# Moving steps of three statistics chains between VectorE and GpSimd, and halving the last store, in an eight-core decoder layer

## The chip, the cores and the metric

The kernel runs on all 8 cores of one Trainium2 chip. Each core computes one sequence of the batch (4096 tokens by 1024 columns), with the same program and no exchange between cores. The time is the device time in microseconds of the slowest core; a kernel's figure is the median of its runs. The engines of a core are TensorE (PE in the profile, its weight loads PEld), VectorE (DVE), ScalarE (ACT), GpSimd (POOL) and SyncE (SP), which issues most of the DMAs.

## What is computed

One decoder layer: an adaptive RMSNorm, one input projection, two groups of heads side by side (8 heads of latent attention, 4 heads of retention), one output projection, and a SwiGLU feed-forward layer. Both sub-layers end in an RMSNorm with a gate, added to the residual.

```python
h = rmsnorm(x, pre_norm_mix) * (1 + sc1) + sh1
z = h @ w_in
cq, ckv, kpe, rq, rk, rv, rg = split(z)
y_mla = rmsnorm(mla_group(cq, ckv, kpe, ...), mla_out_norm)
y_ret = retention_group(rq, rk, rv, rg, ...)      # ends in a group norm per head, times silu(rg)
mix = concatenate([y_mla, y_ret]) @ w_out
x = x + g1 * rmsnorm(mix, post_norm_mix)
h = rmsnorm(x, pre_norm_ffn) * (1 + sc2) + sh2
f = (silu(h @ w_gate) * (h @ w_up)) @ w_down
x = x + g2 * rmsnorm(f, post_norm_ffn)
```

## The kernel before

The 4096 tokens are worked in 8 blocks of 512, and each of these in 4 tiles of 128 tokens (`j` from 0 to 3). There are three stages.

The first stage projects the inputs (`z_part`), transposes the latents (`latents`) and does the retention group (`retention`). For every tile, `retention` collects the mean and variance of the four heads with `bn_stats` and `bn_aggr` on VectorE. Then GpSimd adds an epsilon to the variance (`gs<-ba,smallc` in the trace) and raises it to the power -0.5 (`gs<-gs,mhalf`), VectorE makes the negative mean term with one `scalar_tensor_tensor` (`gs<-ba,gs`), and ScalarE normalises the heads out of PSUM into `yn`. GpSimd multiplies `yn` by the gate and SP stores it to HBM (`yg_scr<-yn`).

The second stage is attention, from the last block to the first. Between its matmuls it puts "fill" work: the next queries and keys, and the output projection of the block before (`outproj`, whose `proj` makes one tile). `proj` runs 16 matmuls into two PSUM banks, takes `bn_stats` of each bank and `bn_aggr` into `bag[0:2]` (mean and variance). VectorE then makes mean squared plus variance (`bag<-bag`), GpSimd adds `e2` (`bag<-bag,e`; `e2` is the epsilon of the attention norm, made once per block by `stats`) and takes the power -0.5 (`bag<-bag,mhalf`). VectorE multiplies both banks by that and by a gate (`mixt<-bank,bag,G1b`), GpSimd adds the residual (`xt<-xt,mixt`), and SP stores the tile. In the three shortest blocks (`s < 3`), VectorE also multiplies the tiles on the diagonal of the attention scores by a triangular mask (`PT<-PT,trib`).

The third stage is the feed-forward layer: per block, 22 times `gate_up`, then four tiles of the down projection. A tile is 44 matmuls into two PSUM banks. ScalarE squares each bank and sums the squares (`t<-bank`, with an instruction that reads the accumulator after it). GpSimd adds the two sums (`st<-st`), adds epsilon (a `tensor_scalar`, `st<-st` of L595) and takes the power (`st<-st,mhalf`). VectorE multiplies the two halves of 512 columns by it and by the gate (`t<-bank,st,G2b`), GpSimd adds each half to the residual (`xb<-xb,t`), and SP stores 128 rows by 1024 columns to `out`. The program ends when every store to `out` has landed.

The order of the instructions on each engine isn't the order of the source. `record` writes down all operations with their tiles, and a list scheduler (`_list_schedule`) orders them by a table of durations (`_Fake`): on each engine the operation that is ready and stands earliest in the source goes first. SBUF addresses come from `place`. The kernel is recorded and scheduled four times (`ROUNDS`); each time the times of the schedule go into the next `place`, and the plan with the shortest modelled time is kept. Engines execute their own list in order, and an instruction waits with semaphores for all that it depends on, its own engine included (TensorE on itself excepted).

All element-wise operations go through small helpers, so that a line of the trace is that of the helper: L587 is `act`, L590 `tt` (`tensor_tensor`), L594 and L595 `ts` (`tensor_scalar`), L598 `stt` (`scalar_tensor_tensor`), L603 `cp`, L611 a matmul, L618 a transpose, L581 a DMA.

Of the kernel before, what the change touches and what calls it, by code (L numbers as in the profile page):

```python
# [194 lines left out]
class Sched:  # L195
# [111 lines left out]
        return op  # L307


    def place(self, times=None):  # L310
        for seed in range(200):
            plan = self._place(seed, times)
            if isinstance(plan, list):
                return plan
        if times is not None:
            return None
        raise RuntimeError(plan)
# [242 lines left out]
GAPCAP = 40  # L560
GAPTIME = 5.0
ROUNDS = 4


def bcast(v, dims):
# [6 lines left out]
def record(nc, S, dr, arena, psum):  # L572
# [16 lines left out]
    def tt(eng, out, a, b, op, r, w):  # L589
        return OP(eng, lambda g: g.tensor_tensor(out=out, in0=a, in1=b, op=op), r, w)  # L590
# [424 lines left out]
    def retention(sb, R, j, ro=7):  # L1015
        if True:
            rkT, bd = R["rkT"], rqBD[sb % 2]
            tb = sb * 4 + j
            bk = zbank()
            ub = zbank()  # L1020
            ro = zbank() if ro is None else ro
            RO = PS[ro]
            ROk = PSB[ro]
            mm([(PS[bk][:, i * 256:(i + 1) * 256], rkT.v[:, i * 512 + j * 128:i * 512 + (j + 1) * 128],
                 bd.v[:, j * 512 + i * 256:j * 512 + (i + 1) * 256], True, True, {}) for i in range(2)], [(rkT, j)] + [(bd, (j, e)) for e in range(2)], [PSB[bk]])
            sc = S.buf("scm", 512, BF16)
            tt("dve", sc.v, PS[bk], Dm.v, ALU.mult, [PSB[bk], Dm], [sc])
            rv = R["rv", j]
            rqk = R["rqk", j]
            lst = []  # L1030
            for h in range(4):
                kwa = dict(tile_position=(0, 64)) if h % 2 else {}
                lst.append((PS[ub][(h % 2) * 64:(h % 2) * 64 + 64, (h // 2) * 128:(h // 2 + 1) * 128], rqk.v[:, 256 + h * 64:256 + (h + 1) * 64],
                            rv.v[:, h * 128:(h + 1) * 128], True, True, kwa))
            mm(lst, [rqk, rv], [PSB[ub]])
            lst = []
            for h in range(4):
                lst.append((RO[:, h * 128:(h + 1) * 128], bd.v[:, j * 512 + h * 128:j * 512 + (h + 1) * 128],
                            Sbf.v[:, (h // 2) * 128:(h // 2 + 1) * 128], True, False, {}))
                lst.append((RO[:, h * 128:(h + 1) * 128], sc.v[:, h * 128:(h + 1) * 128], rv.v[:, h * 128:(h + 1) * 128],  # L1040
                            False, True, {}))
            mm(lst, [(bd, (j, e)) for e in range(2)] + [Sbf, sc, rv], [ROk])
            for i in range(2):
                stt(Sf.v[:, i * 128:(i + 1) * 128], Sf.v[:, i * 128:(i + 1) * 128], sm("dec", i), PS[ub][:, i * 128:(i + 1) * 128], ALU.mult, ALU.add,
                    [PSB[ub], (Sf, i), smallc], [(Sf, i)])
            cp("pool", Sbf.v, Sf.v, [Sf], [Sbf])
            bs = S.buf("bs", 24)
            ba = S.buf("ba", 8)
            gs = S.buf("gs", 8)
            for h in range(4):  # L1050
                OP("dve", lambda g: g.bn_stats(out=bs.v[:, h * 6:(h + 1) * 6], in_=RO[:, h * 128:(h + 1) * 128]), [ROk], [(bs, h)])
            for h in range(4):
                OP("dve", lambda g: g.bn_aggr(out=ba.v[:, h * 2:(h + 1) * 2], in_=bs.v[:, h * 6:(h + 1) * 6]), [(bs, h)], [(ba, h)])
            bav = ba.v.rearrange("p (h t) -> p t h", t=2)
            tt("pool", gs.v[:, 0:4], bav[:, 1], sm("epw"), ALU.add, [ba, smallc], [(gs, 0)])
            tt("pool", gs.v[:, 0:4], gs.v[:, 0:4], mhalf.v, ALU.pow, [(gs, 0), mhalf], [(gs, 0)])
            stt(gs.v[:, 4:8], bav[:, 0], -1.0, gs.v[:, 0:4], ALU.mult, ALU.mult, [ba, (gs, 0)], [(gs, 1)])
            yn = S.buf("yn", 512)
            for h in range(4):
                act(yn.v[:, h * 128:(h + 1) * 128], RO[:, h * 128:(h + 1) * 128], AF.Identity, [ROk, gs], [(yn, h)],  # L1060
                    scale=gs.v[:, h:h + 1], bias=gs.v[:, 4 + h:5 + h])
            tt("pool", yn.v, yn.v, R["sg", j].v, ALU.mult, [yn, R["sg", j]], [yn])
            dma("sp", dr["yg"][tb * 128:(tb + 1) * 128, :], yn.v, r=[yn], w=[(ygD, tb)])
# [183 lines left out]
    def outproj(s, ym):  # L1247
# [18 lines left out]
        def block(j):  # L1266
            tb = s * 4 + j

            def pre():
                yg = S.buf("yg", 512)  # L1270
                dma("sp", yg.v, dr["yg"][tb * 128:(tb + 1) * 128, :], r=[(ygD, tb)], w=[yg])
                yb = S.buf("ygb", 512, BF16)
                ts("dve", yb.v, yg.v, box["sv"].v[:, j:j + 1], ALU.mult, None, None, [yg, box["sv"]], [yb])
                xt = rg["xt3"]()
                dma("sp", xt.v, dr["x"][tb * 128:(tb + 1) * 128, :], w=[xt])
                bk = fbank()
                tr([(PSbf[bk][:, c * 128:(c + 1) * 128], yb.v[:, c * 128:(c + 1) * 128]) for c in range(4)], [yb, identb], [PSB[bk]])
                yT = S.buf("yT", 512, BF16)
                cp("dve", yT.v, PSbf[bk][:, 0:512], [PSB[bk]], [yT])
                box[j] = (yT, xt)  # L1280

            def proj():
                yT, xt = box[j]
                bks = [fbank(), fbank()]
                bst = rg["bst"]()
                bag = rg["bag"]()
                for hf in range(2):
                    one_by_one([(PS[bks[hf]], ym.v[:, c * 512 + j * 128:c * 512 + (j + 1) * 128] if c < 4 else yT.v[:, (c - 4) * 128:(c - 3) * 128],
                                 Wo[c // 2].v[:, c % 2 * D + hf * 512:c % 2 * D + (hf + 1) * 512], c == 0, c == 7, {}) for c in range(8)],
                               [ym, yT] + Wo, [PSB[bks[hf]]])  # L1290
                    OP("dve", lambda g: g.bn_stats(out=bst.v[:, hf * 6:(hf + 1) * 6], in_=PS[bks[hf]]), [PSB[bks[hf]]], [(bst, hf)])  # L1291
                OP("dve", lambda g: g.bn_aggr(out=bag.v[:, 0:2], in_=bst.v), [bst], [(bag, 0)])  # L1292
                stt(bag.v[:, 2:3], bag.v[:, 0:1], bag.v[:, 0:1], bag.v[:, 1:2], ALU.mult, ALU.add, [(bag, 0)], [(bag, 1)])
                e2 = box["e2"]
                tt("pool", bag.v[:, 3:4], bag.v[:, 2:3], e2.v[:, j:j + 1], ALU.add, [(bag, 1), e2], [(bag, 2)])
                tt("pool", bag.v[:, 3:4], bag.v[:, 3:4], mhalf.v[:, 0:1], ALU.pow, [(bag, 2), mhalf], [(bag, 2)])
                for hf in range(2):
                    t_ = rg["mixt"]()
                    stt(t_.v, PS[bks[hf]], bag.v[:, 3:4], G1b.v[:, hf * 512:(hf + 1) * 512], ALU.mult, ALU.mult,
                        [PSB[bks[hf]], (bag, 2), G1b], [t_])  # L1300
                    tt("pool", xt.v[:, hf * 512:(hf + 1) * 512], xt.v[:, hf * 512:(hf + 1) * 512], t_.v, ALU.add,
                       [(xt, hf), t_], [(xt, hf)])
                dma("sp", dr["x1"][tb * 128:(tb + 1) * 128, :], xt.v, r=[xt], w=[(x1D, tb)])
            return pre, proj
# [228 lines left out]
    for si, s in enumerate(order):  # L1533
# [5 lines left out]
        for j in range(4):  # L1539
# [6 lines left out]
            for hf in range(2):  # L1546
                for g_ in range(6):
# [3 lines left out]
                         g_ + q == 0, g_ * 4 + q == NJ - 1, {}) for q in range(n)], [(h1T[g_], q) for q in range(n)] + [W], [PSB[fb[hf]]])  # L1551
                act(t_.v[:, hf * 512:(hf + 1) * 512], PS[fb[hf]], AF.Square, [PSB[fb[hf]]], [(t_, hf), (st, hf)], scale=1.0 / 32.0,
                    accum_out=st.v[:, hf:hf + 1])
            tt("pool", st.v[:, 2:3], st.v[:, 0:1], st.v[:, 1:2], ALU.add, [(st, 0), (st, 1)], [(st, 2)])
            ts("pool", st.v[:, 2:3], st.v[:, 2:3], EPS, ALU.add, 1.0, ALU.mult, [(st, 2)], [(st, 2)])
            tt("pool", st.v[:, 2:3], st.v[:, 2:3], mhalf.v[:, 0:1], ALU.pow, [(st, 2), mhalf], [(st, 2)])
            for hf in range(2):
                hs = slice(hf * 512, (hf + 1) * 512)
                stt(t_.v[:, hs], PS[fb[hf]], st.v[:, 2:3], G2b.v[:, hs], ALU.mult, ALU.mult, [PSB[fb[hf]], (st, 2), G2b], [(t_, hf)])
                tt("pool", xt.v[:, hs], xt.v[:, hs], t_.v[:, hs], ALU.add, [(xt, hf), (t_, hf)], [(xt, hf)])  # L1560
            dma("sp", dr["out"][tb * 128:(tb + 1) * 128, :], xt.v, r=[xt], w=[(outD, tb)])
        h2T = nxt
    OP("sp", lambda g: None, r=[outD])

# [1 line left out]
def build_nc():  # L1566
# [37 lines left out]
    with contextlib.ExitStack() as ctx:  # L1604
# [4 lines left out]
        S0 = Sched()  # L1609
        record(nc, S0, dr, arena, psum)  # L1610
        plan, best = S0.place(), None
        for _ in range(ROUNDS):
            S = Sched(plan)
            S.views = True
            record(nc, S, dr, arena, psum)
            S.schedule()
            if best is None or S.model_time < best[0]:
                best = (S.model_time, plan)
            plan = S0.place(S.times()) or best[1]
        S = Sched(best[1])  # L1620
        record(nc, S, dr, arena, psum)
        with nc.Block() as block:
# [105 lines left out]
```

How the kernel before makes its waits and increments, by code:

```python
    def then_inc(self, *a, **kw):  # L175
        return self
# [359 lines left out]
        def run(e, engobj):  # L536
            for op in self.ops[e]:
                for d in op.waits:
                    if d.is_dma:
                        n = NSEM[d.eng]
                        engobj.wait_ge(dsem[d.eng][d.dma_i % n], 16 * (d.dma_i // n + 1))
                    else:
                        engobj.wait_ge(esem[d.eng], d.count)
                ins = op.emit(engobj)
                if op.is_dma:
                    ins.then_inc(dsem[e][op.dma_i % NSEM[e]], 16)
                elif op.marked:
                    if ins is None:
                        ins = engobj.nop()
                    ins.then_inc(esem[e], 1)
```

## Time and profile before

| what | value |
|---|---|
| median of the runs | 2063.44 us (lowest 2057.67) |
| the profiled execution | 2055.5 us |
| its span on the slowest core (core 6) | 2053.8 us (the cores: 2042.5 to 2053.8) |
| busy share of PE, ACT, DVE, POOL | 93%, 50%, 43%, 32% |
| TensorE's mean granted clock, core 6 | 0.986 |

The profile is one execution. Its span runs from the first to the last instruction of the slowest core, and 1.7 us lie around it. The busy share of an engine is an average over stages with different limits: what an edit is worth is read from the stage in which it lies, and there from the wait that ends last.

### The profile page before, as it was taken

Reading aid. Unit: us, or ns where it says so; the run is one execution under the profiler, and the core shown is the slowest. Engines: PE = TensorE matmul, PEld = TensorE weight load, DVE = VectorE, ACT = ScalarE, POOL = GpSimd, SP = SyncE. Lnnn points to the kernel's source line nnn. Section 1 sums busy time; section 2 is a strip of 40 time slices with the busy share of each in tenths; the row PEclk is TensorE's granted clock in tenths of the full one; section 3 lists DMA queues with packets and bytes.
Section 4 is the critical chain, followed back from the end, with each engine's and each line's share of the span. In section 5 each row is a group of like instructions: output and inputs, shape, how many; then the busy total and the mean of one; then the engine's idle time right before and its main releaser. Section 6 shows DMA issues by size and latency. Waiting matters only on the chain.

```text
span 2053.8 us, 34093 instructions; the slowest of 8 cores (2042.5 to 2053.8 us)
## 1 busy us (share of the span) xinstructions
PE 1919.5 (93%) x9942; PEld 898.2 (44%) x10080; DVE 878.7 (43%) x1789; ACT 1036.9 (50%) x2076; POOL 658.4 (32%) x967
## 2 busy tenths in 40 slices
PE   1789999879999999999988999999999999999998
PEld 1455555434334444443444444444444444444443
DVE  3566777674333545567666523122121313131121
ACT  4555756559999999887785212121211212121111
POOL 2455666442222424355334423030302111020202
PEclk9999999989999999999999999999999999999999
DMA  9766864351001323333437764040211313040101
GB/s 297 238 138 128 202 168 133 113 158 56 34 13 57 91 57 106 88 101 113 132 113 155 185 150 148 1 134 11 90 54 62 82 45 100 11 134 11 62 6 47
DMA packets 112395, 206.52 MB, mean 101 GB/s; under 512 B 59096, under 2 KB 62168, under 8 KB 107992
## 3 DMA queue, kind: packets, MB, share of 16 engines
q1 hardware_dynamic: 108472, 178.65, 27.9%
q0 software_dynamic: 3744, 25.69, 7.8%
q8 instruction: 88, 1.44, 0.3%
q14 instruction: 91, 0.75, 0.1%
HBM read 166.55 MB, written 48.76 MB: 105 GB/s over the span
## 4 chain that ended last, share of the span: by engine, by line
PE 82%; DMA 5%; SPq 3%; issue 3%; ACT 3%; DVE 2%; POOL 1%; POOLq 0%; DVEq 0%; ACTq 0%
PE bank L611 81%; SPq L581 3%; ACT PT L587 1%; PE bank L618 1%; DMA w1f<-w 1%; DMA Wd<-wd 1%; DMA wstage<-wout 1%; DMA yg_scr<-yn 1%; DMA Wu<-wu 1%; DVE PT L590 0%; SPq L584 0%; DMA ckTb<-ck_scr 0%; DMA kpb<-kp_scr 0%; ACT Np L587 0%; POOL bag L590 0%
## 5 line engine op out<-in xcount | busy, mean ns | idle before, releaser
L587 ACT ACTIVATE PT<-bank 128x512 bf16<-128x512 f32 (+1 forms) x1088 | 555.2, 587 | 53.1 <-PE bank L611 48.9
L611 PE MATMUL bank<-Q,KT 96*128 96x512 bf16 (+3 forms) x1152 | 402.3, 364 | 5.7 <-ACT PT L587 2.9
L611 PE MATMUL bank<-PT,V 128*128 128x512 bf16 (+3 forms) x1114 | 381.1, 361 | 16.9 <-DVE PT L590 7.6
L611 PE MATMUL bank<-h2T,Wg 128*128 128x512 bf16 x1408 | 333.5, 379 | 2.5 <-DVE bag L1292 1.5
L587 ACT ACTIVATE sgt<-bank 128x512 bf16<-128x512 f32 x176 | 104.9, 596 | 457.1 <-PE bank L611 438.6
L611 PE MATMUL bank<-h2T,Wu 128*128 128x512 bf16 x1408 | 332.1, 379 | 2.4 <-DVE mixt L598 1.4
L611 PE MATMUL bank<-Wd,h1T 128*128 128x512 bf16 x1376 | 303.0, 379 | 5.5 <-DMA Wd<-wd 3.8
L590 DVE TENSOR_TENSOR h1T<-bank,sgt 128x512 bf16<-128x512 f32 x176 | 121.5, 691 | 379.5 <-PE bank L611 365.1
L611 PE MATMUL bank<-W,hT 128*128 128x512 bf16 (+2 forms) x1263 | 258.9, 358 | 20.1 <-ACT W L587 7.3
L611 PEld LDWEIGHTS bank<-Wd,h1T 128*128 128x128 bf16 x1408 | 137.6, 98 | 170.3 <-issue 5.0
L611 PEld LDWEIGHTS bank<-PT,V 128*128 128x128 bf16 x1152 | 109.8, 97 | 233.4 <-issue 196.0
L611 PEld LDWEIGHTS bank<-h2T,Wu 128*128 128x128 bf16 x1408 | 137.3, 98 | 168.8 <-issue 4.2
L611 PEld LDWEIGHTS bank<-h2T,Wg 128*128 128x128 bf16 x1408 | 136.9, 98 | 165.8 <-issue 3.8
L590 POOL TENSOR_TENSOR st<-st 128x1 f32<-128x1 f32 x32 | 6.2, 193 | 613.6 <-ACT t L587 613.6
L611 PEld LDWEIGHTS bank<-W,hT 128*128 128x128 bf16 x1280 | 124.3, 100 | 136.2 <-issue 33.8
L587 ACT ACTIVATE t<-bank 128x512 f32<-128x512 f32 x64 | 38.2, 597 | 265.3 <-PE bank L611 250.2
L598 DVE SCALAR_TENSOR_TENSOR t<-bank,st,G2b 128x512 f32<-128x512 f32 x64 | 45.1, 747 | 280.1 <-POOL st L590 280.1
L611 PEld LDWEIGHTS bank<-Q,KT 96*128 96x128 bf16 x1152 | 111.8, 97 | 65.1 <-issue 16.2
L590 POOL TENSOR_TENSOR PT<-PT,trib 128x128 bf16<-128x128 bf16 (+1 forms) x120 | 59.3, 511 | 123.3 <-ACT PT L587 122.6
L590 POOL TENSOR_TENSOR xt<-xt,mixt 128x512 f32<-128x512 f32 x64 | 80.0, 1268 | 34.6 <-DVE mixt L598 24.9
L590 POOL TENSOR_TENSOR xb<-xb,t 128x512 f32<-128x512 f32 x64 | 80.2, 1274 | 33.0 <-DVE t L598 33.0
L1291 DVE BATCH_NORM_STATS2 bst<-bank 128x6 f32<-128x512 f32 x64 | 44.4, 697 | 93.9 <-PE bank L611 93.5
(165 smaller groups left out, 2102.7 us busy)
## 6 DMA issues: line engine op xcount, KB each, us to landing
xt<-x SPq DMA_DIRECT2D x64, 512.0 KB, 4.8
x_scr<-xt SPq DMA_DIRECT2D x32, 512.0 KB, 2.6
xa<-x_scr SPq DMA_DIRECT2D x32, 512.0 KB, 3.6
xb<-x_scr SPq DMA_DIRECT2D x32, 512.0 KB
out<-xb SPq DMA_DIRECT2D x32, 512.0 KB
waf<-w_ada SPq DMA_DIRECT2D x4, 2048.0 KB
wadab<-w_ada POOLq DMA_DIRECT2D x8, 1024.0 KB, 10.8
yg_scr<-yn SPq DMA_DIRECT2D x32, 256.0 KB, 9.0
```

What stands on the lines that cost most here:

```text
L581: return OP(q, lambda g: g.dma_start(out=out, in_=in_), r, w, dma=True)
L587: return OP("act", lambda g: g.activation(out=out, in_=in_, func=func, **kw), r, w)
L590: return OP(eng, lambda g: g.tensor_tensor(out=out, in0=a, in1=b, op=op), r, w)
L598: return OP("dve", lambda g: g.scalar_tensor_tensor(out=out, in0=a, scalar=sc, in1=b, op0=op0, op1=op1), r, w)
L611: x = g.matmul(out, lhsT=l, rhs=rh, start=st, stop=sp, **kw)
L618: x = g.transpose(out=out, in_=i, identity=identb.v)
L1291: OP("dve", lambda g: g.bn_stats(out=bst.v[:, hf * 6:(hf + 1) * 6], in_=PS[bks[hf]]), [PSB[bks[hf]]], [(bst, hf)])
```

## The change

In `retention`, the epsilon is added to the variance by VectorE and no longer by GpSimd. In `proj`, VectorE adds `e2` to the variance first, and then makes mean squared plus that sum; GpSimd is left with the power alone. In the down projection, one GpSimd `tensor_scalar` (whose first scalar is the second sum, taken from SBUF, and the second one epsilon) does the work of two instructions. For the very last tile (last block, `j == 3`), the residual of the second half is added by VectorE and that of the first by GpSimd, and each half of 512 columns has a store of its own. The planner gets a seed that is 0, with which its search starts where it started before; its table sees the changed operations.

```diff
-    def place(self, times=None):
-        for seed in range(200):
+    def place(self, times=None, first=0):
+        for seed in range(first, first + 200):
...
+SEED = 0
...
-            tt("pool", gs.v[:, 0:4], bav[:, 1], sm("epw"), ALU.add, [ba, smallc], [(gs, 0)])
+            tt("dve", gs.v[:, 0:4], bav[:, 1], sm("epw"), ALU.add, [ba, smallc], [(gs, 0)])
             tt("pool", gs.v[:, 0:4], gs.v[:, 0:4], mhalf.v, ALU.pow, [(gs, 0), mhalf], [(gs, 0)])
...
                 OP("dve", lambda g: g.bn_aggr(out=bag.v[:, 0:2], in_=bst.v), [bst], [(bag, 0)])
-                stt(bag.v[:, 2:3], bag.v[:, 0:1], bag.v[:, 0:1], bag.v[:, 1:2], ALU.mult, ALU.add, [(bag, 0)], [(bag, 1)])
                 e2 = box["e2"]
-                tt("pool", bag.v[:, 3:4], bag.v[:, 2:3], e2.v[:, j:j + 1], ALU.add, [(bag, 1), e2], [(bag, 2)])
+                tt("dve", bag.v[:, 2:3], bag.v[:, 1:2], e2.v[:, j:j + 1], ALU.add, [(bag, 0), e2], [(bag, 1)])
+                stt(bag.v[:, 3:4], bag.v[:, 0:1], bag.v[:, 0:1], bag.v[:, 2:3], ALU.mult, ALU.add, [(bag, 0), (bag, 1)], [(bag, 2)])
                 tt("pool", bag.v[:, 3:4], bag.v[:, 3:4], mhalf.v[:, 0:1], ALU.pow, [(bag, 2), mhalf], [(bag, 2)])
...
-            tt("pool", st.v[:, 2:3], st.v[:, 0:1], st.v[:, 1:2], ALU.add, [(st, 0), (st, 1)], [(st, 2)])
-            ts("pool", st.v[:, 2:3], st.v[:, 2:3], EPS, ALU.add, 1.0, ALU.mult, [(st, 2)], [(st, 2)])
+            ts("pool", st.v[:, 2:3], st.v[:, 0:1], st.v[:, 1:2], ALU.add, EPS, ALU.add, [(st, 0), (st, 1)], [(st, 2)])
             tt("pool", st.v[:, 2:3], st.v[:, 2:3], mhalf.v[:, 0:1], ALU.pow, [(st, 2), mhalf], [(st, 2)])
             for hf in range(2):
                 hs = slice(hf * 512, (hf + 1) * 512)
                 stt(t_.v[:, hs], PS[fb[hf]], st.v[:, 2:3], G2b.v[:, hs], ALU.mult, ALU.mult, [PSB[fb[hf]], (st, 2), G2b], [(t_, hf)])
-                tt("pool", xt.v[:, hs], xt.v[:, hs], t_.v[:, hs], ALU.add, [(xt, hf), (t_, hf)], [(xt, hf)])
-            dma("sp", dr["out"][tb * 128:(tb + 1) * 128, :], xt.v, r=[xt], w=[(outD, tb)])
+                end = si == NSB - 1 and j == 3
+                tt("dve" if end and hf else "pool", xt.v[:, hs], xt.v[:, hs], t_.v[:, hs], ALU.add, [(xt, hf), (t_, hf)], [(xt, hf)])
+                if end:
+                    dma("sp", dr["out"][tb * 128:(tb + 1) * 128, hs], xt.v[:, hs], r=[(xt, hf)], w=[(outD, (tb, hf))])
+            if not end:
+                dma("sp", dr["out"][tb * 128:(tb + 1) * 128, :], xt.v, r=[xt], w=[(outD, tb)])
...
-        for _ in range(ROUNDS):
+        for k in range(ROUNDS):
...
-            plan = S0.place(S.times()) or best[1]
+            plan = S0.place(S.times(), SEED * (k + 1)) or best[1]
```

## Rows read from the trace of the kernel before

**Rows 1.** The head line of the page, for the slowest core.

```profile
span 2053.8 us, 34093 instructions; the slowest of 8 cores (2042.5 to 2053.8 us)
```

**Rows 2.** The chain of waits that ended last, as shares of the span by engine.

```profile
PE 82%; DMA 5%; SPq 3%; issue 3%; ACT 3%; DVE 2%; POOL 1%; POOLq 0%; DVEq 0%; ACTq 0%
```

**Rows 3.** Busy time by stretch: stretch, length, busy us and instructions (PE, PEld, DVE, ACT, POOL), clock, DMA.

```profile
77.00:200.00 123.00, 110.64 (x763) 60.14 (x774) 78.06 (x250) 70.43 (x157) 63.61 (x102) 0.92 0.62 149
...
345.00:480.00 135.00, 109.19 (x609) 53.04 (x617) 94.14 (x238) 79.79 (x175) 60.17 (x82) 0.91 0.44 132
...
900.00:1235.00 335.00, 306.44 (x1596) 141.62 (x1623) 194.93 (x354) 194.35 (x351) 142.06 (x180) 0.99 0.52 136
1235.00:2045.00 810.00, 807.91 (x3721) 366.77 (x3749) 181.31 (x286) 157.38 (x320) 124.49 (x200) 1.00 0.20 62
```

**Rows 4.** Waits of TensorE from 0 to 480 us: total, times, longest.

```profile
PE bank L611 <- DVE gs L598: 3.2, 1, 3.2
```

**Rows 5.** Waits of TensorE from 480 to 1260 us.

```profile
PE bank L611 <- DVE mixt L598: 1.9, 3, 1.0
PE bank L611 <- DVE bag L1292: 1.9, 2, 1.5
```

**Rows 6.** Instructions in order of time from 2044 us: start, length, instruction, idle before.

```profile
2045.09 0.19 ACT L587 ACTIVATION_READ_ACCUMULATOR t<-bank 128x1 f32 x1
2045.42 0.19 POOL L590 TENSOR_TENSOR st<-st 128x1 f32<-128x1 f32 x1 [4.46 <-ACT t L587]
2045.77 0.19 POOL L595 TENSOR_SCALAR st<-st 128x1 f32<-128x1 f32 x1 [0.16 <-POOL st L590]
2046.11 0.55 POOL L590 TENSOR_TENSOR st<-st,mhalf 128x1 f32<-128x1 f32 x1
2046.77 1.41 DVE L598 SCALAR_TENSOR_TENSOR t<-bank,st,G2b 128x512 f32<-128x512 f32 x2 [7.84 <-POOL st L590]
2047.72 2.48 POOL L590 TENSOR_TENSOR xb<-xb,t 128x512 f32<-128x512 f32 x2 [1.06 <-DVE t L598]
2050.33 0.33 SPq L581 DMA_DIRECT2D out<-xb  x1
```

**Rows 7.** The same view from 2050.2 us: the second of the two additions by itself.

```profile
2048.94 1.26 POOL L590 TENSOR_TENSOR xb<-xb,t 128x512 f32<-128x512 f32 x1
```

**Rows 8.** Busy time by stretch around the last store; the last two numbers are DMA's.

```profile
2051.00:2052.00 1.00, 0.00 (x0) 0.00 (x0) 0.00 (x0) 0.00 (x0) 0.00 (x0) 0.50 0.87 356
2052.00:2053.00 1.00, 0.00 (x0) 0.00 (x0) 0.00 (x0) 0.00 (x0) 0.00 (x0) 0.50 0.43 168
```

**Rows 9.** Instructions of the tile `bag`: shortest, median and longest in ns.

```profile
L598 DVE SCALAR_TENSOR_TENSOR bag<-bag x32: 218/219/1055, 620.9 to 1205.7; 128x1 f32<-128x1 f32 x32
L590 POOL TENSOR_TENSOR bag<-bag,e x32: 179/190/620, 621.4 to 1206.2; 128x1 f32<-128x1 f32 x32
```

**Rows 10.** Instructions of the tile `gs`, in the same form.

```profile
L590 POOL TENSOR_TENSOR gs<-ba,smallc x32: 197/202/290, 102.6 to 454.6; 128x4 f32<-128x4 f32 x32
L598 DVE SCALAR_TENSOR_TENSOR gs<-ba,gs x32: 140/156/974, 104.1 to 456.5; 128x4 f32<-128x4 f32 x32
```

**Rows 11.** Instructions in order of time, at 958 and at 969 us.

```profile
958.87 2.70 DVE L590 TENSOR_TENSOR PT<-PT,trib 128x128 bf16<-128x128 bf16 x3
958.88 2.54 POOL L590 TENSOR_TENSOR xt<-xt,mixt 128x512 f32<-128x512 f32 x2
...
960.43 0.32 PE L611 MATMUL bank<-PT,V 128*128 128x384 bf16 x1 [0.76 <-DVE PT L590]
...
969.06 0.55 DVE L590 TENSOR_TENSOR PT<-PT,trib 128x128 bf16<-128x128 bf16 x3
```

**Rows 12.** Groups by line, shapes apart: busy us, mean ns, then idle before and releaser.

```profile
L595 POOL TENSOR_SCALAR Wo<-wstage,ogh 128x512 bf16<-128x512 f32 x16 | 11.9, 752 | 22.5 <-DMA wstage<-wout 14.3 <-ACT PT L587 5.7 <-DVE gs L598 1.9
...
L598 DVE SCALAR_TENSOR_TENSOR bag<-bag 128x1 f32<-128x1 f32 x32 | 8.2, 256 | 3.0 <-DVE bag L1292 0.2
...
L590 DVE TENSOR_TENSOR tturn<-tturn,twhole 128x1536 f32<-128x1536 f32 x1 | 1.8, 1758 | 0.1
```

## The prediction

> **What bounds the kernel now.** I read the head of the page first, then the chain of waits, then the busy time by stretch. The reader should see that the chain runs through TensorE for 82% of the span [rows 1, 2]: an edit on another engine counts only where TensorE waits for it, or where TensorE has stopped. The stretches say where that is [rows 3]. In the feed-forward stage, 1235 to 2045 us, TensorE is busy for 807.9 of 810 us; nothing on another engine is late there. TensorE does stand idle in three stretches: 12.4 us of 77 to 200, 25.8 of 345 to 480 and 28.6 of 900 to 1235, together 66.8 us. At the very end it has finished, and the last tile's chain alone sets the time: squares, sums, power, products, additions, store [rows 6].
>
> **The retention chain (32 tiles).** Removed: a GpSimd addition of 0.20 us [rows 10]. On GpSimd, one such step after another costs 0.35 us from start to start (2045.42 to 2045.77 in rows 6), so that is what leaves the chain. Added: a VectorE addition on the same four columns. The nearest row is the `scalar_tensor_tensor` on them, 0.16 us at the median [rows 10]; with a wait on its own engine I bound it by 0.16 and 0.35 us. The chain gets shorter by 0 to 0.19 us, GpSimd is relieved of 32 x 0.20 = 6.4 us, and VectorE gets 32 x 0.16 = 5.1 us more. Engine changes stay the same in number, since the power remains on GpSimd. In the whole stage TensorE waits once for the end of this chain, 3.2 us [rows 4]: at most 0.2 us can come of that. Behind the added instruction on VectorE stand the rotations and casts of the next tile, which hold PSUM banks; the list scheduler puts them around it. I take 0.
>
> **The output-projection chain (32 tiles).** Removed: a GpSimd addition of 0.19 us [rows 9], again 0.35 us of chain. Added: one VectorE addition on one column, between the 0.22 us of the neighbouring step [rows 9] and 0.35 us. The step with the mean squared only moves behind it. The chain is shorter by 0 to 0.13 us. TensorE waits five times for what comes out of these steps, 3.8 us in all [rows 5], so at most 5 x 0.13 = 0.7 us is to be had. VectorE now waits for `e2` where GpSimd did; `e2` is made a whole tile of matmuls earlier, so I cost that at nothing; were it late, the masks and the PSUM copies of attention would queue behind it. I take 0 here too.
>
> **What both moves expose.** The new VectorE additions read two operands from SBUF. Rows 11 show what this can cost: three mask products, also with two SBUF operands, take 2.70 us beside two GpSimd additions that span 2.54 us, and 0.55 us a little later; TensorE idles 0.76 us behind one of them. The existing step on `bag` shows the same thing: 219 ns at the median, 1055 ns at worst [rows 9], 256 ns in the mean [rows 12]. So the mean cost of being held is 37 ns, and the worst 0.84 us. For 64 new steps that makes 64 x 0.037 = 2.4 us of VectorE time, and 64 x 0.84 = 54 us as the far end; TensorE feels only the part that it waits for. The other end is a gain of 0.2 + 0.7 = 0.9 us from the two shorter chains. Between -0.9 and +2.4 us I take 0: the lower row, the mean, is what 32 existing steps of this kind actually paid, and most of it lies in stretches in which TensorE doesn't wait.
>
> The Trainium skill, "SBUF — State Buffer", section "Who interferes with whom", states a rule that speaks against this change: a VectorE instruction with two SBUF inputs contends with a GpSimd instruction that reads SBUF, and whichever comes second is blocked until the other has finished. Rows 11 agree with it, 2.70 against 0.55 us. By it the two engines that finish the last tile would not work side by side; the next part works the end out both ways.
>
> **The last tile.** Before [rows 6 to 8]: GpSimd's sum starts at 2045.42, its epsilon step at 2045.77, the power at 2046.11, the products at 2046.77. The two additions run from 2047.72 and from 2048.94, the second until 2050.20. SP issues at 2050.33. The transfer fills 0.87 us of the next full microsecond and 0.43 of the one after: 1.30 us, from about 2051.13 (0.80 after the issue) to 2052.43. The span ends 1.37 us later.
>
> After: one GpSimd step falls away, so the power starts at 2045.77 and the products at 2046.42 (0.35 earlier); they end at 2047.83. GpSimd adds the first half from 2047.37 until about 2048.6. VectorE's addition has no row of its own size; a third of the 1536-column subtraction is 0.59 us [rows 12], and half of the product pair 0.71 us [rows 6]; I take 0.65. If VectorE runs freely, it is done at 2048.55; if it is held until GpSimd ends, at 2049.25. The first store is issued at 2048.75 and moves its half, 0.65 us, from 2049.55 to 2050.2. The second one is issued at 2049.1 (free) or 2049.4 (held). Free, its data wait for those of the first half and end at 2050.85; held, they run from 2050.2 to 2050.85. Either way the span ends 1.37 later, at 2052.2: 1.6 us gained, and the holding is hidden behind the first half's transfer. Of the 1.6, 0.35 is the removed step and the rest is the second addition, less what the second issue costs.
>
> Bounds. The new `tensor_scalar` takes a scalar from SBUF; at 128x1 no row shows that. With an immediate it is 0.19 us [rows 6]; the nearest row with a scalar from SBUF is 0.75 us at 512 columns [rows 12]. I take 0.2, since the new one has a single column; the far end takes 0.55 off the gain. If stores of half rows took as long as that of whole rows, 1.30 us each, the end would be 2049.55 + 2.6 + 1.37 = 2053.5, a gain of 0.3. If both halves finished in a shorter time than I assume, 2.0. So the tail gives 0.3 to 2.0 us; I take 1.6.
>
> In the other 31 tiles, the step taken from GpSimd (31 x 0.34 = 10.5 us) is hidden by the next matmuls: TensorE loses 2.1 of 810 us there [rows 3]. Were that cover gone, the 10.5 us would be a gain.
>
> **The sum.** 2055.5 - 1.6 = 2053.9 us for the profiled execution (span 2052.2). The median before, 2063.44, lies 7.9 above that execution and the lowest run 2.2 above it; all three average 2058.9. Less 1.6, the average gives 2057.3 and the median 2061.8; I put the forecast between, at 2060.
>
> **Rivals.**
> (a) The planner orders anew. The table of durations sees an operation leave GpSimd and others arrive on VectorE in each of 64 chains, and the times of one round decide the SBUF addresses of the next. Order and addresses can thus change anywhere, and with them which transfer waits for which buffer. For it: the 66.8 us of idle time lie just where loads and weights meet the work. Against it: the shortest of four plans is kept, and 93% of the span is matmuls that remain. If a fifth of that idle time goes or comes, it is 13 us: 2047 or 2073. The cores of one execution already differ by 11.3 us with the same program [rows 1].
> (b) Slower, through the holding of VectorE by GpSimd. The place is 900 to 1235 us, where VectorE's masks feed TensorE directly and GpSimd's residual additions run in pairs of 2.5 us [rows 11]. The price is up to 0.84 us for each held step. It decides from the point at which TensorE loses more than 1.6 us through it, that is two fully held steps, or 25 ns for each of the 64. With one in eight held and waited for: 8 x 0.84 - 1.6 = +5.1 us, 2065.
> (c) The halves don't run side by side. For it rows 11, against it nothing; but it gives the same end to 0.1 us, as worked out above, and so belongs to the forecast.
>
> **How the numbers follow.** The forecast, within a few us of 2060, gets 0.55; (a) for the better 0.16, (a) for the worse 0.20; (b) 0.09. The range takes in both ends of (a) from the two bases: 2057.3 - 13 = 2044 and 2061.8 + 13 = 2075. A measurement of this kernel can tell about 2%, 41 us, from no change. No term here reaches that; only a plan that removes, or adds again, more than half of the idle time could, which I give 0.02 and 0.03 out of (a). That leaves 0.95 for no difference that counts.
>
> **What would show it.** In the tail after: one GpSimd `tensor_scalar` ahead of the power, 0.35 us less between the accumulator's reading and the products; a VectorE addition that lasts well over 0.65 us or starts as GpSimd's ends (held); two issues by SP 0.33 to 0.65 us apart; 7.1 us from the last accumulator reading to the end of the span in place of 8.7. The stretch 1235 to 2045 should keep its length. Median lengths of the added VectorE steps of 0.15 to 0.25 us, with a few near 1 us, and no more TensorE waits on `gs`, `bag` or `PT` than now, would bear out the zeros. The prediction is wrong if TensorE's idle time in the three stretches moves by more than 13 us, or if those waits grow by several us.

## The result and the profile after

The kernel after runs at a median of 2041.37 us (lowest 2036.62) against 2063.44 (lowest 2057.67). The ratio is 0.9895, with a 95% interval of 0.9876 to 0.9914: a gain of about one per cent, below the lower edge of the forecast range (2044). Executions in which the cores of a die ran at a lower mean granted clock (in one of the five of after 0.85 to 0.87, in the others about 0.99) are left out of this ratio and of every ratio, median and mean that follows.

The head line and the chain by engine, from the page of the kernel after:

```profile
span 2039.6 us, 33917 instructions; the slowest of 8 cores (2027.5 to 2039.6 us)
...
PE 80%; DMA 5%; ACT 4%; DVE 4%; issue 4%; SPq 2%; POOL 1%; DVEq 0%; ACTq 0%; POOLq 0%
```

The profiled execution took 2041.4 us, 14.1 less than that of before (2055.5). The rest of the difference between the kernels, 7.6 us, lies outside the two profiles: in that comparison the runs of before averaged 2061.1 us, 5.6 above its profiled one, and those of after 2039.4, 2.0 below. What follows explains the 14 us that the traces show.

Busy time by stretch of the kernel after, columns as in [rows 3]:

```profile
77.00:200.00 123.00, 112.12 (x816) 63.07 (x827) 80.82 (x273) 78.15 (x174) 69.96 (x107) 0.97 0.70 161
...
345.00:480.00 135.00, 118.00 (x667) 57.03 (x678) 104.46 (x262) 90.94 (x195) 57.97 (x77) 0.97 0.44 130
480.00:900.00 420.00, 413.75 (x2012) 176.62 (x2051) 190.95 (x254) 400.77 (x786) 142.46 (x191) 1.00 0.25 67
900.00:1235.00 335.00, 311.11 (x1598) 143.00 (x1627) 190.91 (x370) 194.07 (x346) 139.01 (x163) 0.99 0.54 138
1235.00:2045.00 810.00, 795.47 (x3665) 361.04 (x3691) 182.52 (x284) 154.88 (x314) 116.74 (x162) 1.00 0.20 61
```

Against [rows 3], TensorE is busy for 8.8 us more of the stretch 345 to 480 and 4.7 us more of 900 to 1235, and the clock of the first of them rises from 0.91 to 0.97. (The last stretch ends after this kernel does; its 795 us are no loss.) Since the work slides between fixed stretches, I also compared the two kernels by progress: the columns of all matmuls are added up in order of time, and I read when a given share of them is done, averaged over the eight cores.

```
share of TensorE's columns done    17.5%   20%    40%    52.5%   57.5%   90%    97.5%
reached in the kernel before, us   428     493    881    1154    1250    1854   1993
after minus before, us             -1.3   -11.5   -9.1   -13.7   -13.7  -13.8  -13.8
```

Ten microseconds come in one place: the passage from projection to attention, between 428 and 493 us. Some two are lost again by 881 us, and 4.6 more gained by 1154; I did not follow these two to a cause. From 1250 us on nothing changes until the last tile, which adds 1.4. In the mean of the eight cores, TensorE's idle time from 77 to 1235 us fell from 65.9 to 55.1 us (10.8 less, of which 7.4 in 415 to 490), and its busy time from 1925.7 to 1921.7 (4.0 less for the same matmuls). All this is one execution of each kernel.

The passage in the kernel before, by stretches of 10 us; the number after POOL's count is the granted clock:

```profile
450.00:460.00 10.00, 3.71 (x10) 1.09 (x10) 8.42 (x20) 2.42 (x6) 6.94 (x9) 0.65 0.59 170
460.00:470.00 10.00, 6.05 (x21) 2.38 (x22) 3.88 (x6) 4.64 (x10) 2.78 (x5) 0.67 0.34 122
```

and in the kernel after:

```profile
450.00:460.00 10.00, 7.92 (x42) 3.53 (x40) 7.21 (x19) 7.46 (x16) 3.73 (x6) 1.00 0.34 105
460.00:470.00 10.00, 9.50 (x44) 4.15 (x44) 7.71 (x12) 9.58 (x20) 3.48 (x5) 1.00 0.32 83
```

Before, 31 matmuls in 20 us; after, 86. Most of that is idle time, but the matmuls that do run are slower as well, which the timeline of the kernel before shows (start, length, instruction, idle before it and what ended it):

```profile
448.80 0.38 PE L611 MATMUL bank<-Q,KT 96*128 96x512 bf16 x1
449.53 4.34 POOL L595 TENSOR_SCALAR Wo<-wstage,ogh 128x512 bf16<-128x512 f32 x5
449.75 1.02 DVE L603 COPY KT<-kpb 32x2048 bf16<-32x2048 bf16 x1 [5.49 <-DMA kpb<-kp_scr]
450.78 0.89 DVE L1051 BATCH_NORM_STATS2 bs<-bank 128x6 f32<-128x128 f32 x4
...
452.65 0.38 PE L611 MATMUL bank<-ckTb,Wk 128*128 128x512 bf16 x1 [3.03 <-DVE ba L1053]
454.72 0.63 PE L611 MATMUL bank<-Q,KT 96*128 96x512 bf16 x1
...
458.64 1.01 PE L611 MATMUL bank<-ckTb,Wk 128*128 128x512 bf16 x2 [3.29 <-DVE KT L603]
461.53 0.69 POOL L595 TENSOR_SCALAR Wo<-wstage,ogh 128x512 bf16<-128x512 f32 x1 [4.45 <-DMA wstage<-wout]
462.19 1.43 POOL L590 TENSOR_TENSOR PT<-PT,trib 128x128 bf16<-128x128 bf16 x3
463.53 0.58 PE L611 MATMUL bank<-PT,V 128*128 128x512 bf16 x1 [3.88 <-POOL PT L590]
```

Three things are to be read here. First, each engine works through its list in order: VectorE stands for 5.49 us at a copy whose load (`kpb`, a part of the keys) isn't there, while the statistics that free TensorE's bank (`bs<-bank`) are behind it; GpSimd stands for 4.45 us at a weight scaling whose load isn't there, with the mask that TensorE needs (`PT<-PT,trib`) behind that. Second, TensorE stands 3.03, 3.29 and 3.88 us. Third, after the first of these gaps its granted clock falls to 0.5, that is 1.2 GHz: the score matmul takes 0.63 us at 454.72 and took 0.38 at 448.80. On this core the clock stays there for 13.7 us.

In the kernel after, on its slowest core, the largest gap of TensorE from 415 to 490 us is 1.54 us, and the clock holds; on two other cores, with a gap of 3.2 and one of 2.3 us, it falls for 3.4 us. In the mean of the eight cores the clock is at 0.5 for 15.8 us of this stretch before, and for 0.9 after. Yet GpSimd waits for weight loads no less than before, as its timeline of the kernel after shows:

```profile
449.02 0.69 POOL L596 TENSOR_SCALAR Wo<-wstage,ogh 128x512 bf16<-128x512 f32 x1 [6.73 <-DMA wstage<-wout]
...
451.46 1.43 POOL L591 TENSOR_TENSOR PT<-PT,trib 128x128 bf16<-128x128 bf16 x3 [0.17 <-ACT PT L588]
```

It stands 6.73 us at a scaling, but the mask behind it could not have started before 451 us, when ScalarE has made its input. For GpSimd, what differs is what is queued behind the wait, not the length of the wait.

The last tile after, in order of time, which answers to [rows 6, 7]:

```profile
2032.53 0.19 ACT L588 ACTIVATION_READ_ACCUMULATOR t<-bank 128x1 f32 x1
2032.90 0.30 POOL L596 TENSOR_SCALAR st<-st 128x1 f32<-128x1 f32 x1 [4.95 <-ACT t L588]
2033.34 0.56 POOL L591 TENSOR_TENSOR st<-st,mhalf 128x1 f32<-128x1 f32 x1
2034.01 1.41 DVE L599 SCALAR_TENSOR_TENSOR t<-bank,st,G2b 128x512 f32<-128x512 f32 x2 [8.09 <-POOL st L591]
2034.96 1.26 POOL L591 TENSOR_TENSOR xb<-xb,t 128x512 f32<-128x512 f32 x1 [1.06 <-DVE t L599]
2035.59 1.19 DVE L591 TENSOR_TENSOR xb<-xb,t 128x512 f32<-128x512 f32 x1 [0.17 <-DVE t L599]
2036.36 0.83 SPq L582 DMA_DIRECT2D out<-xb  x2
```

From the accumulator's reading to the end of the span it is 7.1 us on this core, and 7.09 to 7.29 over the eight; before it was 8.51 to 8.74. The two additions overlap in time, but VectorE's takes 1.19 us and ends 0.56 us after GpSimd's (2036.78 and 2036.22). The rows around the two stores, which answer to [rows 8]:

```profile
2037.00:2038.00 1.00, 0.00 (x0) 0.00 (x0) 0.00 (x0) 0.00 (x0) 0.00 (x0) 0.68 0.82 318
2038.00:2039.00 1.00, 0.00 (x0) 0.00 (x0) 0.00 (x0) 0.00 (x0) 0.00 (x0) 0.50 0.54 207
```

DMA is busy for 0.82 and 0.54 us of them, 1.36 together (before: 1.30), and the packets of the trace follow each other without a gap from 2037.2 to 2038.7.

### The profile page after: what moved, and what is told of

The parts are those of the page before. It is cut to its first block, busy times and chain, and to the rows that moved or that the text cites. A ratio compares the mean times of both kernels' runs of the same rounds, so it can differ in the third digit from the quotient of the medians.

```text
span 2039.6 us, 33917 instructions; the slowest of 8 cores (2027.5 to 2039.6 us)
## 1 busy us (share of the span) xinstructions
PE 1915.7 (94%) x9941; PEld 894.4 (44%) x10080; DVE 885.4 (43%) x1854; ACT 1042.9 (51%) x2080; POOL 640.1 (31%) x870
## 4 chain that ended last, share of the span: by engine, by line
PE 80%; DMA 5%; ACT 4%; DVE 4%; issue 4%; SPq 2%; POOL 1%; DVEq 0%; ACTq 0%; POOLq 0%
PE bank L612 79%; ACT PT L588 2%; DMA waf<-w_ada 2%; DMA Wd<-wd 1%; PE bank L619 1%; SPq L582 1%; SPq L585 1%; DMA hT<-xn 0%; DVE hT L596 0%; DMA ckTb<-ck_scr 0%; DMA kp_scr<-kpT 0%; ACT xn L588 0%; ACT yn L588 0%; DVE PT L591 0%; DVE mixt L599 0%
## 5 line engine op out<-in xcount | busy, mean ns | idle before, releaser
L596 POOL TENSOR_SCALAR st<-st 128x1 f32<-128x1 f32 x32 | 9.6, 299 | 637.0 <-ACT t L588 636.8
L612 PEld LDWEIGHTS bank<-Q,KT 96*128 96x128 bf16 x1152 | 111.4, 97 | 62.3 <-issue 13.8
L1292 DVE BATCH_NORM_STATS2 bst<-bank 128x6 f32<-128x512 f32 x64 | 44.4, 696 | 98.4 <-PE bank L612 96.1
```

Of the source, the lines that this page charges most:

```text
L596: return OP(eng, lambda g: g.tensor_scalar(out=out, in0=a, scalar1=s1, scalar2=s2, op0=op0, op1=op1), r, w)
L612: x = g.matmul(out, lhsT=l, rhs=rh, start=st, stop=sp, **kw)
```

## The experiments

The change edits operations and, through the planner, moves others. So the first runs take these apart. One kernel holds both versions of each edit (`GS` the retention chain, `BAG` the output projection's, `TAIL` the down projection and the last tile, each old or new), and three settings say which version the planner sees when it places addresses, which the list scheduler sees when it orders, and which is emitted in that order:

```python
record(nc, S0, dr, arena, psum, *PLAN)      # four rounds of place() from these
...
record(nc, SO, dr, arena, psum, *ORDER)     # the best plan's addresses
SO.schedule()
record(nc, S, dr, arena, psum, *RUN)        # what runs
S.like = [o.seq for o in SO.order]          # in that order
```

My theory was that the new order and addresses make the gain, and the rival that the shorter chains do. The kernel before itself spread from 2050 to 2080 us in these comparisons, so the ratios have intervals of 0.2 to 0.7%; inside a kernel I use progress and idle time, each from one profiled execution and in the mean of its eight cores, against the profiled execution of before.

**The chains alone, in the old order.**

```diff
 PLAN = ORDER = ("old", "old", "old")
-RUN = ("old", "old", "old")
+RUN = ("new", "new", "old")
```

> Kernel before, with its own order of instructions and its own SBUF addresses kept word for word, but with the changed retention and output-projection chains put in their places (tail as before). Theory A, the gain of 20 us came from the planner's new order and addresses: 2058 to 2063 us, the same as before. Rival B, it came from the shorter chains themselves: 2041 to 2046 us.

Ratio 1.0028 (0.9975 to 1.0082); TensorE's progress 0.6 us ahead at the end; idle time in 415 to 490 us 13.5 (before 13.3). The two chains give nothing that can be seen by themselves.

**The new order with the old chains.**

```diff
 PLAN = ORDER = ("new", "new", "new")
-RUN = ("new", "new", "new")
+RUN = ("old", "old", "new")
```

> The changed kernel, with its order and addresses kept, but with the old retention and output-projection chains put back (the new tail stays). Theory A (order and addresses): 2039 to 2044 us, the gain stays whole. Rival B (the chains): it goes back to about 2058 to 2062 us.

Median 2038.24, ratio 0.9890 (0.9822 to 0.9959), with 5.6 us of idle time in the passage (after: 5.9). The whole gain is there without the two edits; they matter through what the planner made of them. In its profile this kernel ends 18.9 us ahead, 5.1 more than after, and has that lead before the passage (7.2 us at 17.5% of the columns; after: 1.3). So the new chains may even cost something in the new order; the ratios (0.9890 and 0.9895) can't tell, and it stays open.

**The tail alone.** The addresses of before, and old chains (`PLAN` old; `ORDER` and `RUN` old, old, new).

> Kernel before, same addresses and order, with the shorter sum and the split end of the last tile alone. The sum of the prediction: 1.6 us less at the end (0.3 to 2.0), so 2059 to 2062 us, and some 8 us from the last matmul to the end of the span in place of 9.7. If a held VectorE addition is not hidden behind the first store: under 1 us.

Ratio 0.9980 (0.9935 to 1.0025). From the last accumulator reading to the end: 7.2 us on each of the eight cores, 1.3 less than before. That is the one part of the edit whose own effect can be seen, and it is below what the ratio resolves.

**Addresses and order apart.** First the addresses of after with all operations old (`PLAN` new, the rest old), then the addresses of before with all operations new (`PLAN` old, the rest new); the order is made afresh in both.

> All instructions as before, but with the SBUF addresses that the planner found for the changed kernel; the order is scheduled afresh for them. If the addresses carry the gain: 2041 to 2046 us. If the order that the changed instructions lead to carries it: 2056 to 2063 us. In between, both.

> All instructions as changed, with the SBUF addresses of the kernel before; the order is scheduled afresh. If the order that the changed instructions lead to is enough by itself: 2041 to 2046 us. If order and addresses have to go together: in between, 2048 to 2056; if it was the addresses: about 2058.

Ratios 0.9978 (0.9938 to 1.0018) and 1.0026 (0.9963 to 1.0089). The first gains 7.0 us in the passage and gives 5.2 of its lead back between 1154 and 1200 us, so that it ends 3.2 ahead. The second doesn't gain in the passage (13.6 us idle), gets 3.4 around 1100 us and ends 5.4 ahead. Neither half carries the whole gain: the addresses bring most of the passage, but only together with the order that goes with them is it kept.

**Another plan with no edit at all.** The kernel before, its planner's search started elsewhere.

```diff
-SEED = 0
+SEED = 200
```

> The instructions of the kernel before, all of them, with another seed of the planner (200 in place of 0), so other addresses and the order that goes with them. Theory A, the planner alone moves the time by ten microseconds or more: over 8 us away from before, on either side. Rival, the plan matters little (my prediction's 13 us being too wide): within 4 us of before.

Median 2049.0, ratio 0.9913 (0.9872 to 0.9954); 5.3 us idle in the passage, 9.4 us ahead at the end. By the ratios, a change of seed can't be told from the change under study; by progress it is worth 9.4 of its 13.8 us. This is one other seed; a third was not measured.

**One entry of a queue.** Is it a single transfer that makes the passage? In the kernel before, the load of a block of latents for the keys (`ckTb<-ck_scr`) is issued at 462.83 and lands 8.05 us later; TensorE stands for the last 1.21 us of that. I moved that one entry of SP's list 15 issues ahead, all else in the order of before:

```diff
+sp = [o for o in SO.order if o.eng == "sp"]
+sp.insert(215, sp.pop(230))
```

> Kernel before, nothing changed but SP's own list: the load of the 14th key block (ckTb, issued at 462.8 us in the profile of before, behind 15 issues that nobody needs yet) is moved in front of those 15. Theory A1, the ten microseconds between 428 and 493 us are lost because this load stands behind them on SP: TensorE's idle time there falls by 6 to 10 us, and the whole to 2050 to 2055 us. Rival: the keys wait for something else (the ring of three buffers, GpSimd's queue), and then it stays within 2 us of before.

Ratio 1.0027 (0.9982 to 1.0072), which can't be told from before; in the profile the passage became 4.4 us longer, with 18.3 us idle (before 13.3). The timeline of its slowest core:

```profile
464.23 0.69 POOL L609 TENSOR_SCALAR Wo<-wstage,ogh 128x512 bf16<-128x512 f32 x1 [7.79 <-DMA wstage<-wout]
464.89 1.43 POOL L604 TENSOR_TENSOR PT<-PT,trib 128x128 bf16<-128x128 bf16 x3
...
466.23 0.58 PE L625 MATMUL bank<-PT,V 128*128 128x512 bf16 x1 [9.09 <-POOL PT L604]
```

TensorE no longer waits for the keys. But the weight load now stands behind them, the scaling on GpSimd waits 7.79 us for it, the mask stands behind the scaling, and TensorE waits 9.09 us for the mask. So the late key load by itself was not the cause; in this run, taking that wait away lengthened another.

The reverse, in the kernel after: the same load put one place later, behind a load that waits for GpSimd.

```diff
+sp.insert(224, sp.pop(223))
```

> The changed kernel, nothing else changed but SP's list: the load of the 14th key block is put behind the one issue that follows it (a load of yg that waits for GpSimd, and was issued 5.9 us later). Theory A1: that load comes 6 us later and 4 to 6 us of the gain are lost, 2043 to 2047 us. Rival (the place of this load does not matter): 2039 to 2042 us, as the changed kernel.

Ratio 0.9882 (0.9841 to 0.9924) against before: the total can't tell it from after. In the profile the passage lost 6.4 of its ten microseconds (progress from -2.2 to -6.0 us, in after from -1.3 to -11.5), with 9.4 us idle, and it ends 7.5 us ahead in place of 13.8. Its timeline, then the stretch that holds it:

```profile
460.27 9.02 SPq L595 DMA_DIRECT2D ckTb<-ck_scr  x2
463.08 0.59 PE L625 MATMUL bank<-ckTb,Wk 128*128 128x512 bf16 x1 [3.90 <-DMA ckTb<-ck_scr]
```

```profile
460.00:470.00 10.00, 6.92 (x18) 2.61 (x19) 3.15 (x5) 3.36 (x7) 1.26 (x1) 0.66 0.16 54
```

One gap of 3.90 us, and the matmuls after it take 0.59 us again, at a clock of 0.66 in that stretch (after: 1.00). In the passage, a single place in one list is worth several microseconds here, by one execution; all its eight cores are idle for longer there (8.5 to 11.3 us) than any of after (4.9 to 6.6).

**The sibling with transposes on TensorE.** To see whether the edits do the same in a kernel with another plan, I replaced the 48 transposes that DMAs make with transposes on TensorE, and planned that kernel with all edits old and with all edits new.

```diff
-            elif sb > 1:
-                dmat(hT.v[...], xn.v[...], r=[(xn, j)], w=[(hT, j)])
...
-            if sb == 1:
+            if sb >= 1:
...
-        early = sb in order[:2]
+        early = True
```

> A sibling of the kernel before: its instructions, but all 48 transposes by DMA replaced by TensorE's (32 matmuls of 128x128 for each, and VectorE's copies out of PSUM), planned afresh. It is the base of the next two. 48 x 8 transposes of some 0.06 us each make 23 us more of TensorE, so 2075 to 2095 us.

> The same sibling with all edits of the change, planned afresh. Theory A (the edits give 1.4 us at the end, the plan anything up to 20 us on either side): between 20 us below and 20 above te_old, with the last 8.5 us of the span shorter by 1.4. Rival B (the shorter chains gain by themselves): 15 to 22 us below te_old, as in the change.

The sibling with old edits: median 2057.4, ratio to before 0.9995 (0.9964 to 1.0025). I had expected it slower, and it wasn't: TensorE was busy 18.2 us longer (1943.9 against 1925.7) and idle 17.2 us less from 77 to 1235 us (48.7 against 65.9). With all edits new: 2054.1, ratio 0.9979 (0.9957 to 1.0001), 3.3 us below its sibling's median; in the profiles 2.2 us of progress and 1.4 of tail. The sibling with old edits had only 4.3 us of idle time in the passage, and the new one has 5.0: where the old plan isn't bad there, the same edits give no ten microseconds. The rival, that the edits themselves bring them, falls here a second time.

**The weight loads later.** In the sibling with old edits, the loads of the output weights and their scalings moved 500 places back in the order, so that no mask of the passage stands behind one.

```diff
+wo = [o for o in SO.order[2090:2900] if o.seq in SO.wo]
+SO.order = delayed(SO.order, set(wo), 500, needs)
```

> te_old with its own order and addresses, except that the loads and scalings of the output weights that lie in the passage to attention stand 500 places later. Theory A3, TensorE idles in that passage because urgent work stands behind these on GpSimd, SP and the DMA queues: 5 to 10 us below te_old, TensorE's idle time between the first key block and 70 us after it cut by half. Rival (the time is lost elsewhere): within 3 us of te_old.

Median 2065.8, ratio to before 1.0040 (1.0014 to 1.0067): 8.4 us slower than without, where I had expected 5 to 10 less. The passage itself does as expected: idle time there falls from 4.3 to 2.0 us, from 422 to 474 us it is 3.4 us quicker, and TensorE's wait for a mask (2.14 us at 470.54 in the sibling) is gone. Then comes this:

```profile
527.17 0.81 SPq L595 DMA_DIRECT2D wstage<-wout  x2
...
530.87 0.33 SPq L595 DMA_DIRECT2D yg<-yg_scr  x1
531.50 0.33 SPq L595 DMA_DIRECT2D cqTb<-cq_scr  x1
...
534.73 1.86 PE L622 MATMUL bank<-cqTb,Wq 128*128 128x512 bf16 x4 [5.67 <-DMA cqTb<-cq_scr]
```

The load of the next queries now stands behind the weight loads in SP's list, and TensorE waits 5.67 us for it. SP itself waits 20.7 us from 490 to 560 us for GpSimd's scalings of the weights; in the sibling it waits for none there. By a quarter of the columns the lead of 1.7 us over the sibling had become a lag of 10.9. The same shift in the kernel before, and in that after, was not measured, so what the weight loads cost there is not shown.

## Why the prediction was wrong

**Right: the last tile.** Forecast 1.6 us, measured 1.3 to 1.4. The step from the accumulator's reading to the products shrank from 1.68 us [rows 6] to 1.48, 0.20 where I took 0.35: the `tensor_scalar` with a scalar from SBUF takes 0.30 us and not 0.2, within its far end. VectorE's addition was held, and the first store hid that, as worked out (the transfers of the two halves leave no gap): rival (c) at no cost. By the Trainium skill, "SBUF — State Buffer", section "Who interferes with whom", VectorE's addition should be blocked until GpSimd's has ended. The run agrees: GpSimd ends at 2036.22, and 0.59 us (an estimate, a third of the 1536-column row in [rows 12]) after that is 2036.81; it ended at 2036.78.

**Right, as far as shown: the zeros of the two chains.** The tile views of the kernel after (shortest, median and longest in ns), which answer to [rows 9, 10]:

```profile
L591 DVE TENSOR_TENSOR gs<-ba,smallc x32: 144/155/433, 96.3 to 454.7; 128x4 f32<-128x4 f32 x32
...
L599 DVE SCALAR_TENSOR_TENSOR gs<-ba,gs x32: 140/153/1140, 98.0 to 457.4; 128x4 f32<-128x4 f32 x32
```

```profile
L591 DVE TENSOR_TENSOR bag<-bag,e x32: 95/159/1124, 610.2 to 1188.4; 128x1 f32<-128x1 f32 x32
L599 DVE SCALAR_TENSOR_TENSOR bag<-bag x32: 118/219/1296, 611.0 to 1188.6; 128x1 f32<-128x1 f32 x32
```

The added steps take 0.155 and 0.159 us at the median (forecast 0.15 to 0.25), and 0.43 and 1.12 at the longest. TensorE's waits from 480 to 1260 us after, against [rows 5]:

```profile
PE bank L612 <- DVE mixt L599: 3.1, 5, 1.0
...
PE bank L612 <- DVE bag L599: 0.7, 1, 0.7
```

Together 3.8 us, as before (1.9 + 1.9). The bound of 0.7 us was too wide: the 1.9 us behind L1292 in [rows 5] end with `bn_aggr`, ahead of the steps that change. The run with the chains alone bears out both zeros in the old order, to 0.5% by its ratio and to 0.6 us by its progress. Rival (b), slower through held steps, doesn't show in these waits; in the new order up to 5 us of it are not excluded, since the old chains ended that much further ahead there.

**Right: the cover of the feed-forward stage.** From 60% of the columns on, after stays 13.8 us ahead to a tenth; the 31 x 0.34 us taken from GpSimd there gave nothing.

**Wrong: rival (a), in its chance and in one term of its price.** The step that failed is "the planner orders anew", given 0.16 for the better, with a forecast in which the new plan costs and gains nothing. It was the whole result but for the tail's 1.4 us. I counted for the old plan that the shortest of four is kept; but that is the shortest by the planner's table. What made the passage slow on the chip is loads that come late, with urgent work behind the instructions that wait for them; that the table doesn't see this is my reading, and no run shows it. The run with another seed shows that a plan 9.4 us further ahead lay one changed number away. The four other plans that ran, one of them with both versions of the chains, end 3.2, 5.4, 9.4, 13.8 and 18.9 us of progress ahead of the plan of before (the addresses alone, the new operations in the old addresses, the seed, after itself, after's plan with the old chains). Three of the four share their addresses with one another or with before, so they are few independent draws; but all point one way, and by them the plan of before was a poor one. That a better plan was likelier than a worse one could not be read from the rows before; giving a worse plan 0.20 and a better one 0.16 was a guess.

The size, a fifth of 66.8 us idle or 13 us, was near for the idle time: 10.8 went in the mean of the cores (on the slowest cores the three stretches fell from 66.8 to 51.8, though the work has slid in them). The missing term is the clock. TensorE's busy time fell by 4.0 us as well: in the old plan's passage, matmuls after the gaps ran at 1.2 GHz (0.63 us for 0.38), and the 15 us less at that clock account for most of it (half of TensorE's busy time at 1.2 GHz from 415 to 490 us is 4.0 us before and 0.4 after). An idle microsecond in such a place cost more than itself. 10.8 + 4.0 is 14.8, and 13.8 of it reaches the end. With the tail's 1.4 this puts the profiled execution 15 us lower in the mean of the cores, and 14.1 on the slowest. The rest of the 21.7 us between the averages of the runs, 7.6, is the place of the profiled executions among the others. I can't show a cause for that part. The lower edge of the range, 2044, allowed a gain of 14.6 us (13 and the tail's 1.6) from a kernel before at 2058.9; it ran at 2061.1 in the mean, so the base doesn't explain the miss.

**What stays open.** That order and addresses together make the gain is shown, and that most of it lies in the passage. Which entry makes the ten microseconds is not: the late key load alone is not it (the move ahead made the passage 4.4 us longer), nor is moving the weight loads in the sibling a gain. What the runs show is a set of queues in which, in both trials, the wait that was taken away was followed by a longer one elsewhere.

## What to carry to other kernels

An edit of a kernel whose order comes from a planner is two changes, the edit and a new plan; separate them by running the new operations in the old order and the old ones in the new, and run the old kernel with another seed to see what a plan alone is worth (here 0.9% with one other seed, against 1.3 us, under 0.1%, for the one part of the edit that shows by itself). In the profile, look for engines that stand at an instruction waiting for a load, and at what is queued behind it: here that is where the new order won most. When TensorE's idle time is priced, read the granted clock of the stretch beside it.

## What was not expected of the hardware

- In the passage of the kernel before, TensorE stood idle for 3.03 us, the granted clock fell to 0.5, and with two more gaps of 3.29 and 3.88 us it stayed there for 13.7 us (13.7 to 17.1 over the eight cores); the 512-column matmul took 0.58 to 0.63 us in place of 0.38. After a single gap of 3.90 us in another run it stayed there for 6.8 us.
- GpSimd's `tensor_scalar` on a single column takes 0.30 us with a scalar from SBUF, and 0.19 with two immediates [rows 6].
- Replacing 48 DMA transposes with TensorE's added 18.2 us to TensorE's busy time and took 17.2 us from its idle time: no change in the total that the ratio (0.9964 to 1.0025) resolves.
